# A hybrid decoder layer on eight cores: reordered instruction lists at the head, in the E sets and around three groups of sums

## The edit

Nothing is computed otherwise; instructions change places, and two one-element activations are added that only load a table. In TensorE's list, the products of chunk 3 for k-blocks 0 to 3 go between `eprod` 2, 3 and 4; `ssum(0)` and `ssum(1)` go from before k-block 12 to before k-block 14; each `sum4` but the last goes two groups later, and the last one product later. In ScalarE's list, an Exp on one element stands before the first `eexp`, and an Ln before the first `rc`. In VectorE's list, `wscale(2)` changes places with `wt(1)`, `wscale(3)` follows `eh(2)`, and `tree(2)` comes two `wt` earlier; `eh(6)` and `eh(7)` go to the middle of n = 5 and n = 6, `e8` to n = 7; `pair` goes ahead of the mixing products, the last one between the two.

```diff
@@ TensorE, the first four chunks
-                        if j == 3:
-                            ssum(0)
-                            ssum(1)
                         if j == 1:
-                            for m in range(2, 6):
-                                eprod(m)
+                            eprod(2)
+                            slices(range(2), (3,))
+                            eprod(3)
+                            slices(range(2, 4), (3,))
+                            eprod(4)
+                            eprod(5)
                             e.wait_ge(s_ex, 3)
-                            slices(range(4), (2, 3))
+                            slices(range(4), (2,))
...
                             elif kk == 14:
+                                ssum(0)
+                                ssum(1)
@@ TensorE, second half of w_out, and the first MLP unit
-                if j in (11, 19, 27):
-                    sum4((j - 11) // 8)
+                if j in (13, 21, 29):
+                    sum4((j - 13) // 8)
...
+                    if u == 0 and x == 4:
+                        sum4(3)
                     if split and x == 3:
-                        if u == 0:
-                            sum4(3)
@@ ScalarE
             squares01(0)
+            e.activation(out=warm[:], in_=eps_c[:], func=AF.Exp)
             for i in range(3):
                 eexp(i)
...
             squares01(3)
+            e.activation(out=warm[:], in_=eps_c[:], func=AF.Ln)
@@ VectorE, the tables
             wt(0)
-            wt(1)
             wscale(2)
             for i in range(3):
                 eh(i)
-            wt(2)
-            wt(3)
             wscale(3)
+            wt(1)
             wscale(4)
-            for i in range(4, 9):
+            for i in range(2, 7):
                 wt(i)
             tree(2)
-            wt(9)
-            wt(10)
+            for i in range(7, 11):
+                wt(i)
             wt(11)
...
-                if n == 6:
-                    for i in range(6, 8):
-                        eh(i)
+                if n == 7:
                     e8()
                 for b in vplan(2 * n)[0] + vplan(2 * n)[1]:
                     vread(b)
...
+                if n in (5, 6):
+                    eh(n + 1)
                 if n - 1 in UB:
                     kdone(UB.index(n - 1), 0)
@@ VectorE, gate and mixing
+                if ng >= 3 and (ng - 1) % 4 >= 2:
+                    pair(ng - 1)
                 if h == 1:
                     for cg in range(2):
+                        if ng == 15 and cg == 1:
+                            pair(15)
...
-                if ng >= 3 and (ng - 1) % 4 >= 2:
-                    pair(ng - 1)
-            pair(15)
```

## The program it belongs to

```python
h = rmsnorm(x, norm_mix_g)
z = h @ w_in                         # 2048 -> [ssm 1024 | u 1024 | v 1024]
y_ssm = s5_mixer(z[..., :1024], ...) # complex diagonal state space, 64 groups x 64 states, GLU gate
y_sgu = sgu_mixer(z[..., 1024:], ...)# gelu(u) * (causal 128x128 mixing of layernorm(gelu(v)) + b)
mixed = concat(rmsnorm(y_ssm), rmsnorm(y_sgu))
x = x + mixed @ w_out                # 2048 -> 2048
h = rmsnorm(x, norm_mlp_g)
x = x + square(relu(h @ w_up)) @ w_down   # 2048 -> 8192 -> 2048
return rmsnorm(x, norm_final_g)
```

## Baseline

| | before |
|---|---|
| median of 3 runs | 1642.38 us (1642.26 to 1642.61) |
| profiled execution: its time, its span | 1640.56 us, 1639.0 us |
| spans of the 8 cores | 1636.2 to 1639.0 us |
| TensorE matmul busy | 1565.7 us (96%) |
| VectorE busy | 1227.9 us (75%) |
| ScalarE busy | 605.2 us (37%) |
| GpSimd busy | 312.9 us (19%) |
| granted TensorE clock, mean over the span | 0.991 to 0.992 |

### One profiled run, no edit

The page is one execution under the profiler, slowest core; times in us unless marked ns, Lnnn a source line. Parts: engine busy times, 40 slices in busy tenths (PEclk is TensorE's granted clock), DMA queues, the critical chain, the costliest instruction groups (busy, mean ns, idle before and its releaser), DMA issues.

```text
span 1639.0 us, 27101 instructions; the slowest of 8 cores (1636.2 to 1639.0 us)
## 1 busy us (share of the span) xinstructions
PE 1565.7 (96%) x8210; PEld 759.9 (46%) x8372; DVE 1227.9 (75%) x3559; ACT 605.2 (37%) x816; POOL 312.9 (19%) x484
## 2 busy tenths in 40 slices
PE   3999999999999999999999999999999999999995
PEld 1444454545456556544444444444444444444442
DVE  7877888888767467564689887677777777677887
ACT  4674645555351324462644400242003410144122
POOL 2000036767000045137000000000000000000100
PEclk9999999999999999999999999999999999999998
DMA  9953445555762836794635556655566556565856
GB/s 168 166 100 62 78 76 125 106 114 107 142 106 36 166 82 139 125 224 66 96 52 86 83 89 90 90 83 88 89 90 87 83 89 91 85 89 85 131 76 205
DMA packets 46476, 169.85 MB, mean 104 GB/s; under 512 B 5856, under 2 KB 7264, under 8 KB 41472
## 3 DMA queue, kind: packets, MB, share of 16 engines
q0 software_dynamic: 30160, 125.93, 51.2%
q1 hardware_dynamic: 16176, 42.18, 8.6%
HBM read 274.35 MB, written 17.56 MB: 178 GB/s over the span
## 4 chain that ended last, share of the span: by engine, by line
PE 87%; DVE 7%; issue 2%; DMA 2%; ACT 1%; POOL 0%; DVEq 0%; ACTq 0%; POOLq 0%
PE PA L1078 23%; PE PB L1078 21%; PE PA L761 20%; PE PA L805 5%; PE PA L964 5%; PE PA L767 3%; DVE arena L1462 2%; DMA arena<-w_hist 2%; PE PA L938 2%; PE PB L661 2%; PE PA L1118 1%; PE PA L1110 1%; PE PB L964 1%; PE PB L888 1%; DVE arena L2120 1%
## 5 line engine op out<-in xcount | busy, mean ns | idle before, releaser
L1078 PE MATMUL PA<-arena 128*128 128x512 bf16 x1756 | 391.9, 379 | 3.7 <-DVE arena L2039 1.2
L761 PE MATMUL PA<-arena 128*128 128x512 bf16 x1637 | 375.7, 380 | 2.5 <-ACT arena L1196 0.3
L1078 PE MATMUL PB<-arena 128*128 128x512 bf16 x1631 | 363.3, 379 | 2.5 <-DVE arena L2009 0.7
L1078 PEld LDWEIGHTS PA<-arena 128*128 128x128 bf16 x1792 | 175.2, 98 | 214.0 <-issue 4.3
L1078 PEld LDWEIGHTS PB<-arena 128*128 128x128 bf16 x1664 | 162.7, 98 | 197.3 <-issue 1.2
L1645 DVE SCALAR_TENSOR_TENSOR arena<-PB,arena 128x128 bf16<-128x128 f32 x896 | 196.0, 284 | 74.2 <-PE PB L661 73.9
L761 PEld LDWEIGHTS PA<-arena 128*128 128x128 bf16 x1680 | 160.2, 98 | 178.2 <-issue 2.9
L2039 DVE TENSOR_TENSOR arena<-arena,PA 128x512 f32<-128x512 f32 x184 | 119.2, 682 | 34.0 <-PE PA L1078 28.8
L1386 ACT ACTIVATE arena<-PA 128x512 f32<-128x512 f32 x16 | 9.3, 583 | 290.9 <-PE PA L1078 290.9
L805 PE MATMUL PA<-arena 128*128 128x512 bf16 x491 | 113.0, 379 | 1.1
L2039 DVE TENSOR_TENSOR arena<-arena,PB 128x512 f32<-128x512 f32 x136 | 88.6, 683 | 33.1 <-PE PB L1078 33.0
(11 more groups left out here) (268 smaller groups left out, 1912.4 us busy)
## 6 DMA issues: line engine op xcount, KB each, us to landing
arena<-slabs POOLq DMA_DIRECT2D x146, 512.0 KB, 6.1
arena<-xp POOLq DMA_DIRECT2D x30, 1024.0 KB, 10.8
arena<-w_uv POOLq DMA_DIRECT2D x4, 2048.0 KB, 17.6
arena<-xT SPq DMA_DIRECT2D x16, 512.0 KB, 7.8
yT<-arena SPq DMA_DIRECT2D x32, 256.0 KB, 3.0
tab<-arena SPq DMA_DIRECT2D x8, 768.0 KB, 11.1
arena<-tab SPq DMA_DIRECT2D x8, 768.0 KB, 5.8
arena<-w_hist POOLq DMA_DIRECT2D x3, 1024.0 KB, 27.9
```

Of the source, the lines that this page charges most:

```text
L761: i = e.matmul(bank[2 * (k % 2) + h], lhsT=xr[n % 4][:, 256 * kk + 128 * cc:256 * kk + 128 * cc + 128], rhs=Wssm[:, kk, 512 * h:512 * h + ...
L1078: o = e.matmul(bank_of(u, m), lhsT=w_[:, i, :], rhs=X[:, i, :], start=(first and i == 0), stop=(i == 7), skip_group_check=not first)
```

## A guess before measuring

TensorE was taken to bound the kernel. Gains of 2 (head) + 4.3 (E sets) + 3 (sums of squares) + 1.2 (pair sums) = 10.5 us, less 1 us: 1642.4 - 9.5 = 1633 us, between 1629.5 and 1637.

## On the chip

New time over old: 0.9956, so close to no change.

The changed kernel takes 1635.96 us, the median of 6 runs, against 1642.42 us for the kernel before: ratio 0.9956, 95% interval 0.9942 to 0.9969. One of the six executions, in which one die ran at a mean granted clock of 0.87, stands outside the ratio; the other five took 1632.86 to 1636.72 us.

The account below looks back on a forecast made before the run.

Parts of the forecast that it names:

- TensorE's waits and slow stretches: Whole kernel: TensorE is busy for 96% of the span, so only its waits and slow stretches can be given back.
- The head: Kernel start, 3.2 us wait for weight scaling: TensorE about 6 us forward, about 2 us kept, the rest waiting for angles.
- The table load that was counted as saved on ScalarE: At the head: one table load less on ScalarE, included in the estimate of about 6 us.
- The burst of E sets: E-set products: spreading them returns most of a 3.1 us wait and 1.9 us of slow matmuls, say 4.3 us.
- The sums of squares: Four waits totalling 3.3 us (L972): three sums two groups later and the fourth one product later give 3 us.
- 1 us off: Deduction of 1 us for a clock that may fall behind the head's new wait and for VectorE's later fourth sum.
- The pair sums: Gate's pair sum (L922), 1.3 us wait: placing it ahead of the mixing products gives 1.2 us.
- strongest way to the other side: Head's new waits and later fourth sum each drop TensorE's clock and delay evictions: nothing left, 1643 us; slower 0.01.

## Looking back

### Why the prediction of 1633 us came near and where it missed

The kernel before took 1642.4 us, the prediction was 1633 us with a range of 1629.5 to 1637, and the changed kernel takes 1635.96 us: 6.5 us gained where 9.4 were forecast. The main cause of the gain is the spreading of the E sets: it took away a wait of 3.1 us on TensorE and the slow matmuls behind it. From TensorE's first product with an E set to its first diagonal product behind them it now takes 125.8 us in place of 130.7 us, 4.9 us less, also when the E sets alone were spread (ratio 0.9978, 0.9968 to 0.9989). Three of the four sums of squares and the pair sums gave 3.1 and 1.3 us more.

- **TensorE's waits and slow stretches are what can be given back.** Right. VectorE is as busy as before (1227.7 us against 1227.9 us), and the gain of a core without a new clock loss, 8.2 us, adds up along TensorE's list to within 0.4 us from its waits and slow matmuls.
- **The head: 6 us ahead at 60 us, 2 us kept, since VectorE has a gap to give.** This step failed in size. TensorE was 6.2 us ahead at 60 us, then waited 2.39 us and 0.58 us for angle sets, as foreseen, with 32 matmuls in 8.75 us between the two waits where 32 take 7.07 us. But next to nothing is kept: from the first matmul to the first product with an E set the median core takes 92.45 us in place of 92.93 us, inside the scatter of the cores (91.5 to 94.2 us), and with the head's part alone the ratio is 1.0002 (0.9992 to 1.0012). The waits only changed places: over this stretch TensorE waits 7.3 us in the median core of either kernel, and its waits for angle sets grew from 3.2 to 5.2 us. The slow matmuls moved as well. In the kernel before, six of eight cores ran at a granted clock of 0.50 to 0.61 from 57 to 61 us, behind the wait for weight scaling; in the changed kernel all eight show 1.00 there and 0.66 from 81 to 86 us, behind the wait for the angles. The 2 us rested on 2.69 us of idle time that VectorE showed in one core; five other cores of the same execution had 1.4 us there and two had none. The new order also made VectorE wait 0.2 to 1.0 us for weight pieces. The table load that was counted as saved on ScalarE was only moved: both kernels have 20 of them, 1.28 us each. With the angle sets moved ahead as well, TensorE lost these waits and met one of 3.60 us at 100 us, for an Exp that waits for VectorE's next E set. So VectorE's whole list sets the end of the head. It is busy for 69 of 76 us, and its waits up to the fourth E set sum to 2.2 us before and 1.6 us after; that set starts 74.8 us after TensorE's first matmul before and 74.4 us after it in the changed kernel, the same small step by which TensorE gained.
- **The burst of E sets: 4.3 us.** Right in kind, a little low: 4.9 us. Its ceiling was 3.1 us of waiting and 1.9 us of slow matmuls, and almost all of it came. The 1.9 us set 5.30 us against 3.40 us for rows of 15 matmuls; in core 0 of the same execution the row has 16, and 16 take 3.62 us at the full clock, so the slow stretch was 1.7 us:

```profile
139.01 5.30 PE L761 MATMUL PA<-arena 128*128 128x512 bf16 x16
```

- **The sums of squares: 3 us for all four.** The three that moved two groups on gave 3.1 us (from the last sum of the gate to the first MLP product, 115.3 us to 112.2 us; 2.7 us of it are their waits, 0.4 us is not assigned). The fourth was counted as a gain and was a loss. VectorE reads that sum before anything of the first MLP unit, so one product later means 2.50 us of waiting for it in place of 0.85 us, and a TensorE wait of 2.25 us in place of one of 0.60 us. With this sum alone put back, the 64 MLP units took 751.9 us, as in the kernel before, in place of 753.5 us. So the four together gave 1.5 us. The prediction took 1 us off for this and the head's clock together; this sum alone cost 1.6 us.
- **The pair sums: 1.2 us.** Right: from the first to the last sum of the gate 24.26 us became 22.95 us, and with them alone put back it was 24.26 us again.
- **What the sum left out.** The 9.5 us forecast stands against 8.2 us in a core without a new clock loss (0.5 + 4.9 + 1.3 + 3.1 - 1.6), and the time is that of the slowest of eight. In the profiled execution three cores lost 1.7 us after a wait of 1.35 us at 479 us, two lost 2.7 us from 722 to 738 us, and one 1.8 us after the new 2.25 us wait. The slowest core, 1634.5 us, had all three; the median core ended at 1630.3 us. The kernel before has the wait of 1.35 us as well, about 5 us later, and in its profile no core lost time behind it. What decides is open: over the eight profiles 22 of the 48 cores with the spread E sets lost 1.6 to 1.8 us there, and 3 of the 16 with the old burst, two of these in the cores with the long clock cut that is shown further down. So the spread itself may bring this loss on, and no run tells why. The prediction named a fall of the clock behind the new waits as its strongest way to the other side; the falls came, and cost less than the gain. The new wait of 2.25 us cost 1.0 to 1.8 us more in 6 of the 32 cores that have it.

Behind the wait at 479 us, on the three cores that lost time there, TensorE's clock fell towards the lower of its two levels, 1.2 GHz. Windows of core 0 of the changed kernel: from and to, length, busy us of PE, PEld, DVE, ACT, POOL, then granted clock, DMA share, GB/s.

```profile
480.00:482.00 2.00, 2.00 (x13) 1.01 (x11) 1.48 (x13) 1.57 (x3) 0.09 (x1) 0.58 0.91 139
482.00:484.00 2.00, 2.00 (x6) 0.81 (x5) 0.30 (x4) 0.04 (x1) 0.00 (x0) 0.56 0.86 131
484.00:486.00 2.00, 2.00 (x16) 1.41 (x15) 0.11 (x1) 0.41 (x1) 0.00 (x0) 1.00 1.06 188
```

The engine had been idle for 1.35 us before, and is back at the upper level, 2.4 GHz, in the last row. The Trainium skill, "TensorE: Matmul & The Clock Gate", section "What's actually happening", states that the window in which the clock gate's monitor looks at the engine's activity is free-running and does not reset when a kernel starts. By that rule the same wait may cost the clock in one core and not in the next. The trace agrees, though no run tests it: 1.35 us cost 1.7 us in three cores and nothing in five.

### What to carry to other kernels

A wait taken from the bounding engine pays only as far as the engine that it waited for is not late again at the next place where the two meet. Here 6.2 us won at 60 us were 0.5 us at the first product with an E set. Sum the other engine's list up to that place, and read its idle time in all cores, not in the slowest alone. A sum moved out of one engine's way has a reader: look for who waits for its result before moving it later. Where the time is that of the slowest of eight cores, compare landmarks in all of them, since 8.2 us taken from a core without a new clock loss showed as 6.5 us here.

### What the runs showed of the hardware

From 722 to 738 us two cores of the changed kernel's profile ran at a granted clock of 0.81, which is neither of the two levels of 1.2 and 2.4 GHz, with TensorE busy almost without a gap (7.91 us or more of each 8). Windows of core 3, in the columns of the windows above (busy us of PE, PEld, DVE, ACT, POOL, granted clock, DMA share, GB/s):

```profile
722.00:730.00 8.00, 8.00 (x33) 3.34 (x31) 3.16 (x5) 4.40 (x10) 6.21 (x6) 0.83 1.01 263
730.00:738.00 8.00, 8.00 (x33) 3.29 (x31) 4.34 (x8) 0.00 (x0) 5.08 (x5) 0.82 0.66 171
738.00:742.00 4.00, 4.00 (x20) 1.82 (x19) 2.20 (x5) 0.00 (x0) 3.03 (x3) 1.00 0.00 0
```

In the profile of the kernel with the head's part alone, cores 0 and 1 had it from 42 to 203 us and cores 2 and 3 from 1576 us for over 50 us, and this execution took 1659.25 us where the kernel's other compared ones took 1640.46 to 1643.76 us. Core 0:

```profile
28.00:45.00 17.00, 13.55 (x49) 5.00 (x48) 15.81 (x22) 10.12 (x16) 0.00 (x0) 0.87 1.02 155
45.00:100.00 55.00, 55.00 (x273) 23.74 (x272) 48.14 (x79) 36.09 (x40) 1.59 (x3) 0.81 0.82 151
100.00:250.00 150.00, 148.48 (x790) 69.52 (x789) 103.19 (x577) 74.43 (x69) 11.12 (x14) 0.87 0.37 69
250.00:300.00 50.00, 49.91 (x300) 25.05 (x297) 44.60 (x232) 27.65 (x35) 34.74 (x29) 1.00 0.51 112
```

The Trainium skill, "TensorE: Matmul & The Clock Gate", section "Seeing it yourself", names a peak-current limiter that takes a whole die to 13/16 of the clock while three or more of its cores run dense matmuls. The level agrees with 0.81. The extent does not: here two cores of a die showed it, for 15 us, while the two others of the die stayed at 1.00 under the same load, and the measurement decides. What started and ended it was not tried.
